# Forget gates from fp32 tokens in four column groups, and a fourth query slab split earlier

### What is the reference?

```python
z = h @ w_in + b_in
qa, ka, va, qb, kb, vb, fb, ga, gb = jnp.split(z, offs, axis=-1)   # fb: 8 columns
log_f = log_sigmoid(fb)            # its running sum is added to the scores of the second attention
oa = sliding_window_attention(...) ; ob = forgetting_attention(..., log_f)
y = (sigmoid(ga) * (oa @ w_pa) + sigmoid(gb) * (ob @ w_pb)) @ w_o
h = layer_norm(ALPHA * h + y)
q = h @ w_q                        # 2048 query columns: the product-key search
sc = einsum('chpd,hpkd->chpk', q, sub_keys); top 16 of 128 per half, then top 16 of 256
out = layer_norm(ALPHA * h + sum over the chosen experts of gelu(h . u) * g * v)
```

### Which lines change?

The slab of forget gates is no longer one of the projection slabs (18 instead of 19). Its eight columns are loaded by themselves as `w_f`, unsplit, and TensorE multiplies them in plain fp32 with the unsplit tokens `xT`: four products of 132 tokens a step, each into its own group of 32 output partitions. VectorE gathers the four groups into `logf` before the first projection is read. The early loop now takes three slabs of queries, the third of which came behind it before. In the feature loop the fourth query slab's high part is made at block 4 and its low part at block 5; both came behind the loop before. Hunks that only rename an offset (the biases of the later gates) and declare names are left out.

```diff
@@ -39,7 +39,9 @@
 GATE_SCALE = 2.0 ** 15
 
 RING = 4
-N_PROJ = 19
+N_PROJ = 18
+B_GATE = N_PROJ + 1
+QUAD = 32
 N_EARLY = 3
 N_MERGE = 24
 N_OUT = 8
@@ -271,7 +273,8 @@
             return [stack.enter_context(nc.sbuf_tensor(n, s, t)) for n, (s, t) in specs.items()]
 
 
-        cst, ncol, bcol = place(ctx, cst=([P, C_COLS], F32), ncol=([P, 4 * KT], F32), bcol=([P, N_PROJ + 16], F32))
+        cst, ncol, bcol, w_f = place(ctx, cst=([P, C_COLS], F32), ncol=([P, 4 * KT], F32), bcol=([P, B_GATE + 16], F32),
+                                 w_f=([P, KT * HEADS], F32))
         raw, hi, lo = place(ctx, raw=([P, RING, D], F32), hi=([P, RING, D], F32R), lo=([P, RING, D], F32R))
 
         with ExitStack() as s:
@@ -518,6 +522,7 @@
             sp.dma_start(cst[:, :], consts).then_inc(cst_in, 16)
             sp.dma_start(ncol[:, :], norm_cols).then_inc(cst_in, 16)
             sp.dma_start(bcol[:, :], b_cols).then_inc(cst_in, 16)
+            sp.dma_start(w_f[:, :], w_forget).then_inc(w_f_in, 16)
             for n in range(RING):
                 load(sp, n)
 
@@ -623,6 +628,7 @@
                 act.wait_ge(turned, k + 1)
                 if k >= 2:
                     act.wait_ge(hT_lo_done, k - 1)
+                    act.wait_ge(forget_mm, k - 1)
                 nc.scalar.activation(xT[:, k % 2, :], psS[:, k % 2, 0:COLS], ACT.Identity, scale=ncol[:, k:k + 1],
                                      bias=ncol[:, KT + k:KT + k + 1]).then_inc(xT_done, 1)
                 act.wait_ge(xT_done, k + 1)
@@ -631,7 +637,7 @@
                 split_hi(act, n + AHEAD)
                 if n == 1:
 
-                    act.wait_ge(z_done, 1)
+                    act.wait_ge(z_done, P // QUAD)
                     own.link(nc.scalar.activation(logf[:, 1, :], logf[:, 0, :], ACT.Abs))
                     own.link(nc.scalar.activation(logf[:, 2, :], logf[:, 1, :], ACT.Exp, scale=-1.0))
                     nc.scalar.activation(logf[:, 3, :], logf[:, 2, :], ACT.Ln, bias=one[0:HEADS, :]).then_inc(soft_done, 1)
@@ -713,6 +719,8 @@
                     nc.scalar.activation(r_tok[:, t, k * P:(k + 2) * P], sum_cols(k, t, 2), ACT.Identity,
                                          scale=rs1[:, 3, t:t + 1], bias=rs1[:, 4, t:t + 1]).then_inc(unit_act, 1)
             for k in range(KT):
+                if k == 4:
+                    split_hi(act, FIRST_PQ + AHEAD)
                 act.wait_ge(unit_turned, k + 1)
                 gain, shift = ncol[:, 2 * KT + k:2 * KT + k + 1], ncol[:, 3 * KT + k:3 * KT + k + 1]
                 nc.scalar.activation(hT_hi[:, k, 0:SEQ], unit_bank(k), ACT.Identity, scale=gain,
@@ -724,7 +732,8 @@
             for q in range(N_PQ + 1):
                 if q < N_PQ:
                     n = FIRST_PQ + q
-                    split_hi(act, n + AHEAD)
+                    if q >= 1:
+                        split_hi(act, n + AHEAD)
                     act.wait_ge(slab_used, n + 1)
                     if q >= 2:
                         act.wait_ge(sc_mm, q - 1)
@@ -898,29 +907,34 @@
 
 
 
+            dve.wait_ge(forget_mm, KT)
+            each = COLS * QUAD // P
+            for b in range(P // QUAD):
+                rows = slice(b * QUAD, b * QUAD + HEADS)
+                V.tensor_scalar(logf[:, 0, b * each:(b + 1) * each], psT[rows, 0:each], bcol[rows, 0:1], None,
+                                ALU.add).then_inc(z_done, 1)
+            dve.wait_ge(z_done, P // QUAD)
+            own.mark(V.tensor_scalar(logf[:, 4, :], logf[:, 0, :], 0.0, None, ALU.min))
+
             for n in range(N_PROJ):
+                c = n + 1
                 split_lo(dve, n + AHEAD)
                 dve.wait_ge(slab_used, n + 1)
-                bias = bcol[:, n:n + 1]
+                bias = bcol[:, c:c + 1]
 
                 def halves(v):
                     return v.rearrange("p (b c) -> p b c", b=2)
 
-                whole = psT[:, :] if n == 0 else psS[:, n % 2, :]
-                square = banks[5 + n] if 1 <= n < N_EARLY else psS[:, n % 2, 0:SEQ]
+                whole = psS[:, n % 2, :]
+                square = banks[5 + n] if n < N_EARLY else psS[:, n % 2, 0:SEQ]
                 ps = halves(whole)[:, :, 0:HALF]
-                if n == 0:
-                    V.tensor_scalar(halves(logf[:, 0, :]), ps[0:HEADS], bias[0:HEADS, :], None, ALU.add).then_inc(z_done, 1)
-                    dve.wait_ge(z_done, 1)
-                    V.tensor_scalar(logf[:, 4, :], logf[:, 0, :], 0.0, None, ALU.min).then_inc(evacuated, 1)
-                    continue
-                if 1 <= n <= 4 or 7 <= n <= 10:
-                    dst = (qaT[:, n - 1, :] if n <= 4 else qbT[:, n - 7, :])
+                if 1 <= c <= 4 or 7 <= c <= 10:
+                    dst = (qaT[:, c - 1, :] if c <= 4 else qbT[:, c - 7, :])
                     V.tensor_scalar(dst, square, bias, HD ** -0.5, ALU.add, ALU.mult).then_inc(evacuated, 1)
                 else:
-                    dst = kaT[:, :] if n == 5 else vT[:, 0, :] if n == 6 else (
-                        kbT[:, n - 11, :] if n <= 14 else vT[:, n - 14, :])
-                    if n == 5 or 11 <= n <= 14:
+                    dst = kaT[:, :] if c == 5 else vT[:, 0, :] if c == 6 else (
+                        kbT[:, c - 11, :] if c <= 14 else vT[:, c - 14, :])
+                    if c == 5 or 11 <= c <= 14:
 
                         V.tensor_scalar(dst[:, 0:META], ps[:, 1, HALF - META:], bias, None, ALU.add)
                         V.tensor_scalar(dst[:, META:META + HALF], ps[:, 0, :], bias, None, ALU.add)
@@ -931,7 +945,6 @@
                 if n == 3:
 
                     dve.wait_ge(soft_done, 1)
-                    dve.wait_ge(evacuated, 1)
                     own.mark(V.memset(logf[:, 1, :], 1.0))
                     own.link(V.tensor_tensor(logf[:, 4, :], logf[:, 4, :], logf[:, 3, :], ALU.subtract))
                     own.link(V.tensor_tensor_scan(logf[:, 5, SEQ:COLS], logf[:, 1, SEQ:COLS], logf[:, 4, SEQ:COLS],
@@ -1075,6 +1088,8 @@
                 dve.wait_ge(h_done, k + 1)
                 V.tensor_tensor(hT_lo[:, k, 0:SEQ], acc[:, k, :], hT_hi[:, k, 0:SEQ].bitcast(F32),
                                 ALU.subtract).then_inc(hT_lo_done, 1)
+                if k == 5:
+                    split_lo(dve, FIRST_PQ + AHEAD)
                 if k in (1, 2):
                     for t in range(NBLK):
                         unit_piece(KT - 3 + k, t, 1)
@@ -1271,7 +1286,8 @@
                         top_second(k)
 
             for q in range(N_PQ):
-                split_lo(dve, FIRST_PQ + q + AHEAD)
+                if q >= 1:
+                    split_lo(dve, FIRST_PQ + q + AHEAD)
                 dve.wait_ge(pq_hi_done, q + 1)
                 if q >= 2:
                     dve.wait_ge(sc_mm, q - 1)
@@ -1425,15 +1441,19 @@
                          ident[0:META, 0:META]).then_inc(turned, 1)
                 if k >= 1:
                     j = k - 1
+                    pe.wait_ge(xT_done, k)
+                    if j == 0:
+                        pe.wait_ge(w_f_in, 16)
+                    each = COLS * QUAD // P
+                    for b in range(P // QUAD):
+                        last = mm(psT[b * QUAD:b * QUAD + HEADS, 0:each], w_f[:, j * HEADS:(j + 1) * HEADS],
+                                  xT[:, j % 2, b * each:(b + 1) * each], start=j == 0, stop=j == KT - 1)
+                    last.then_inc(forget_mm, 1)
                     pe.wait_ge(hT_lo_done, k)
                     for n in range(N_EARLY):
                         if j == 0:
                             pe.wait_ge(lo_done, n + 1)
-                        halves = [slice(0, HALF), slice(HALF, COLS)] if n == 0 else [slice(0, SEQ)]
-                        for b, cols in enumerate(halves):
-                            out_ap = banks[4 + b][:, 0:HALF] if n == 0 else banks[5 + n]
-                            last = slab(n, n, out_ap, lambda k: hT_hi[:, k, cols], lambda k: hT_lo[:, k, cols],
-                                        [(j, j)], ends=(j == 0, j == KT - 1))
+                        last = slab(n, n, banks[5 + n], tokens, tokens_lo, [(j, j)], ends=(j == 0, j == KT - 1))
                         if j == KT - 1:
                             last.then_inc(slab_used, 1)
             pe.wait_ge(xT_done, KT)
@@ -1444,7 +1464,7 @@
                 if n == N_EARLY + 2:
                     pe.wait_ge(bias_in, 64)
                     mm(psO[0:HEADS, 0, 0:3 * P], relb[:, :], buck[:, :], start=True, stop=True).then_inc(w_mm, 1)
-                if 1 <= n <= 4 or 7 <= n <= 10:
+                if 1 <= n + 1 <= 4 or 7 <= n + 1 <= 10:
                     last = slab(n, n % RING, psS[:, n % 2, 0:SEQ], tokens, tokens_lo, all_k)
                 else:
 
@@ -1800,7 +1820,7 @@
     ga = fb + HEADS
     gb = ga + D
     win = a["w_in"][0]
-    pick = np.concatenate([np.arange(fb, fb + P)] + [np.arange(qa + h * HD, qa + (h + 1) * HD) for h in order] +
```

(11 more changed lines are left out.)

### Where does the old version spend its time?

The page is one execution under the profiler, slowest core; times in us unless marked ns, Lnnn a source line. Parts: engine busy times, 40 slices in busy tenths (PEclk is TensorE's granted clock), DMA queues, the critical chain, the costliest instruction groups (busy, mean ns, idle before and its releaser), DMA issues. The chain is left out here.

```text
span 1662.0 us, 26871 instructions
## 1 busy us (share of the span) xinstructions
PE 1613.9 (97%) x9824; PEld 1493.8 (90%) x9824; DVE 1333.4 (80%) x2851; ACT 739.9 (45%) x1299; POOL 457.9 (28%) x314
## 2 busy tenths in 40 slices
PE   6999999999799999999999999999999999999996
PEld 5897766688688999999999999999999999999996
DVE  4434656565568899999999989769899999899898
ACT  5314644441433535676676744433333333333331
POOL 0000000000011050431233243423555554466650
PEclk9999999999899999999999999999999999999998
DMA  4561111123154487998999899999999999999991
GB/s 148 130 202 39 52 51 51 39 89 102 40 160 133 157 328 240 316 342 280 331 316 337 301 378 306 376 410 368 409 399 407 408 408 405 407 403 405 406 403 69
DMA packets 185442, 438.48 MB, mean 264 GB/s; under 512 B 17832, under 2 KB 102000, under 8 KB 182880
## 3 DMA queue, kind: packets, MB, share of 16 engines
q1 hardware_dynamic: 73872, 227.43, 37.7%
q0 software_dynamic: 44080, 161.06, 26.3%
q10 hardware_dynamic: 67360, 48.28, 8.8%
HBM read 380.57 MB, written 56.13 MB: 263 GB/s over the span
## 5 line engine op out<-in xcount | busy, mean ns | idle before, releaser
L487 PE MATMUL psS<-hT_lo,hi 128*128 128x368 f32 (+2 forms) x1456 | 500.8, 344 | 2.4 <-DVE hT_lo L1076 1.7
L488 PE MATMUL psS<-hT_hi,lo 128*128 128x368 f32 (+2 forms) x1456 | 491.7, 338 | 0.0
L478 DVE TENSOR_TENSOR lo<-raw,hi 128x1024 fp32r<-128x1024 f32 x323 | 394.5, 1222 | 120.3 <-ACT hi L474 118.9
L489 PE MATMUL psS<-hT_hi,hi 128*128 128x368 f32 (+2 forms) x1456 | 489.6, 336 | 0.0
L474 ACT ACTIVATE hi<-raw 128x1024 fp32r<-128x1024 f32 x323 | 340.0, 1053 | 146.4 <-PE psS L489 98.9
L596 POOL DMA_INDIRECT gat<-in_u_rows,idx x144 | 217.3, 1509 | 386.0 <-DVE gat L1253 213.8
L487 PEld LDWEIGHTS psS<-hT_lo,hi 128*128 128x128 f32 x1456 | 273.7, 188 | 26.2 <-issue 11.7
L596 POOL DMA_INDIRECT gat<-in_v_exp,idx x144 | 224.0, 1555 | 233.7 <-DVE gat L1253 151.7
L489 PEld LDWEIGHTS psS<-hT_hi,hi 128*128 128x128 f32 x1456 | 274.0, 188 | 12.0
L488 PEld LDWEIGHTS psS<-hT_hi,lo 128*128 128x128 f32 x1456 | 273.9, 188 | 9.5
L815 ACT ACTIVATE act_hi<-act_t 128x368 fp32r<-128x368 f32 x128 | 65.6, 513 | 287.0 <-DVE act_t L1304 287.0
(11 more groups left out here) (324 smaller groups left out, 2644.1 us busy)
## 6 DMA issues: line engine op xcount, KB each, us to landing
raw<-in_u_exp SPq DMA_DIRECT2D x128, 512.0 KB, 5.8
raw<-in_v_exp SPq DMA_DIRECT2D x128, 512.0 KB, 12.1
gelu_dram<-gelu ACTq DMA_DIRECT2D x128, 184.0 KB, 5.8
gates_dram<-gates ACTq DMA_DIRECT2D x92, 256.0 KB, 6.2
gel_in<-gelu_dram SPq DMA_DIRECT2D x128, 184.0 KB, 13.3
raw<-in_w_merge SPq DMA_DIRECT2D x24, 512.0 KB, 3.5
gate_even<-gates_dram SPq DMA_DIRECT2D x8, 1472.0 KB, 14.3
gate_odd<-gates_dram SPq DMA_DIRECT2D x8, 1472.0 KB, 12.6
```

Source lines behind the costliest of these rows:

```text
L478: nc.vector.tensor_tensor(lo[:, n % RING, :], raw[:, n % RING, :], hi[:, n % RING, :].bitcast(F32), ALU.subtract).then_inc(lo_done, 1)
L487: nc.tensor.matmul(out_ap, w_h, x_l, start=start, stop=False)
L488: nc.tensor.matmul(out_ap, w_l, x_h, start=False, stop=False)
L489: return nc.tensor.matmul(out_ap, w_h, x_h, start=False, stop=stop)
```

### How long did it take before?

| | before |
|---|---|
| time, median of 3 runs | 1664.61 us (1664.49 to 1665.13) |
| profiled execution: its time; its span | 1664.09 us; 1662.0 us |
| granted TensorE clock, mean | 0.992 of full |
| busy share PE / DVE / ACT / POOL | 97% / 80% / 45% / 28% |
| TensorE's wait for `hT_lo` ahead of the first step of the early loop | 1.19 us |
| a step of the early loop, start to start (25.95 to 28.87 us) | 2.92 us |
| TensorE's granted clock, 456 to 462 us | 0.73 |
| start to start of an attention value product of two passes, 64 columns of weights (L1531, 161.88 to 162.24 us) | 0.36 us |
| ScalarE's wait ahead of a block in the feature loop | 1.05 to 1.12 us |
| VectorE's wait ahead of the later blocks there | 1.81 to 1.88 us |

### What did the forecast say?

TensorE was taken to bound the kernel at both places; +0.5 us for the first part and a 3.9 us gain for the second sum to -3.4 us, 1661.2 us, 8 times in 10 between 1657.0 and 1666.0.

### Faster or slower?

| | before | after |
|---|---|---|
| time, median of 6 runs | 1664.96 us (1664.49 to 1668.23) | 1659.96 us (1657.18 to 1660.94) |
| profiled execution: time; span | 1664.09; 1662.0 us | 1659.90; 1657.7 us |
| first product of the fifth of the 19 old slabs (the fourth of the 18 new ones) | 47.83 us | 44.99 us |
| first turn of the feature loop | 428.15 us | 425.39 us |
| first subkey product | 462.74 us | 456.78 us |

A forecast was written before the change was run, and what follows sets the result against it.

The forecast's parts named there:

- The fourth query slab: Behind the feature loop: the 2.17 us wait for the low part goes and nine products take 2.1 us, not 3.75; gain 3.9 us.
- The price of the gates: Early loop: four small fp32 products a step cost TensorE 0.75 us, 6.0 us in all, about 0.5 of it in a wait.
- the forecast's way to a slower kernel: Gate groups don't overlap and each two-pass product costs 0.36 us: gates cost 11.5 us, kernel about 1666.7 us.
- The new wait behind the early loop: VectorE's four gate reads and minimum precede the fourth slab's low-part split, so TensorE waits a new 0.8 us.
- The first part as a whole: Early loop: forget slab removed, gates and new wait added, -5.8 + 5.5 + 0.8 = +0.5 us, about even.
- All of it reaches the end: Behind both places TensorE is busy for nearly all of the span, so time saved at either should reach the end.

### Why was the prediction right in its sum, and where a step of it was wrong?

The forecast was 1661.2 us, 3.4 us faster; measured were 1659.96 us, 5.0 us faster by the medians, within the range given. The main cause of the gain is the fourth query slab: with its two splits inside the feature loop, TensorE no longer waits 2.17 us for the low part and no longer runs the nine products behind the wait at half rate. From the start of the loop's last product to the first subkey product it is 5.8 us in the five profiles with the earlier split and 9.8 us in the three without it, 4.0 us. With that part of the change alone the kernel was 2.7 us faster (ratio 0.9984, 0.9974 to 0.9994). The gates give another 2.3 us on TensorE's timeline: with them alone the feature loop began at 425.88 instead of 428.15 us, though the whole kernel with the gates alone was not clear of the noise (ratio 0.9994, 0.9985 to 1.0003).

- **The fourth query slab, forecast 3.9 us: right.** 4.0 us were measured in the stage behind the loop, with and without the gates. The forecast took the 2.17 us wait and the half-rate products behind it for one cost, and both went: products of that slab start 0.23 us apart from its first one. The whole stretch from the loop's first turn on got 3.2 us shorter in one execution of the change and 4.1 in the other, since the loop's own start at half rate lasted longer in the first. The room in the loop was read rightly too: ScalarE's split of 1.05 us filled the wait ahead of block 4, VectorE's of 1.22 us the one ahead of block 6.
- **The price of the gates, forecast 0.75 us a step, 5.5 us in all: wrong, this step of the sum failed.** The scaling from the one fp32 product of the trace (0.74 us for 384 columns) left everything open between 0.25 us, all groups at once, and 1.02 us, one after the other, and the forecast took a value between the two that no row supported. Measured, the four products hold TensorE for 0.35 us, and a step is 0.31 us longer, 2.1 us for the seven steps that count. Overlap is what makes it so: with three of the four products put into the same output partitions the same eight passes took 0.77 us instead of 0.35, and the kernel 1661.75 instead of 1659.96 us. The same 0.35 us excludes the forecast's way to a slower kernel, in which each of the four products would have taken 0.36 us by itself. The Trainium skill, "TensorE: Matmul & The Clock Gate", section "Measured speedup vs the span model", has products in different column groups run side by side, three of them 2.38 times as fast as in turn; this trace agrees in direction for fp32 products of two passes, 0.77 against 0.35 us where three of the four share one group.
- **The new wait behind the early loop, forecast 0.8 us: right in its mechanism, somewhat larger.** TensorE waited 1.01 us. The forecast let the four reads start at once; VectorE first waited 0.73 us, since the last gate products begin only behind the step before (41.28 us). With the split made ahead of the reads the wait was gone.
- **The first part as a whole, forecast 0.5 us slower: wrong in sign, through the gates.** The first projection slab that both kernels multiply behind the loop begins at 44.99 instead of 47.83 us: 5.6 us for the slab that no longer stands behind the loop (42.27 to 47.83 us before), less 2.1 us for seven steps of gates, less 1.2 us from the end of the loop to the next slab, makes 2.3 us. The other 0.5 us is luck: the first step's gates fell wholly into a wait that was there before, and the step got shorter because TensorE came to full rate earlier in this execution. With the gates alone it did not, and the lead was 2.3 us; in the second execution of the change full rate came later, and the lead at the feature loop was 1.1 us.
- **All of it reaches the end: wrong for 1.5 us in some executions.** The lead was 6.0 us at the first subkey product and 4.5 at the first gelu, because TensorE's clock fell to 1.2 GHz for eleven products of the first u slab, behind a wait of 0.69 us that is in every profile. A second execution of the change without this drop took 1657.48 us. The two parts give 2.3 and 4.0 us where they act, and 1.0 and 2.7 us in the times of the kernels that have one of them; the profiles of both lose 1.5 us at the u stage and 0.5 to 1.0 us in the feature loop, but how many of their executions do so was not measured. That the forecast's sum came within 1.6 us of the measured gain is partly luck: the overpriced gates and this loss have opposite signs.

Open: the drop stood in five of six profiles of kernels with the change or a part of it and in neither of two of the kernel before. Whether that is chance or hangs on when the u stage starts, the runs don't tell.

### What carries over to other kernels?

An operand that is needed right behind a loop should be made inside it, where its engines wait: 2.2 us of wait on TensorE cost 4.0 us here, as half rate followed. A product with few weight columns is worth taking out of a full slab if its columns can be spread over column groups: the groups, not the small weights, make it cheap. When such a product hands many small reads to another engine, put the operand that the next stage waits for ahead of those reads: that order removed the 1.0 us wait of TensorE. The kernel's median was then 1658.25 instead of 1659.96 us, a difference that the scatter of the runs doesn't clear.

### What did the runs show of the hardware?

- The clock's level isn't the same from execution to execution at the same instruction. Early in the kernel it is read from the spacing of products, since the granted clock of the profile stands at 1.00 from 18 to 24 us in both. In two profiles of the same changed kernel, the spacing of products of 512 columns fell from 0.43 to 0.23 us at 21.4 us in the one and only behind the turns, at about 24 us, in the other; the first slab behind the loop then started at 44.99 and 46.55 us, and 0.4 us of that difference was there before the first product. The Trainium skill, "TensorE: Matmul & The Clock Gate", section "What's actually happening", says that the activity is looked at on a schedule that does not begin with the kernel, so that the point of change varies from run to run; these two profiles agree that it varies, from 7.8 to about 10 us after the first product.
- A wait of 0.69 us on TensorE, behind some 80 us at 2.4 GHz in which it stood idle for at most 0.2 us, was followed by 1.2 GHz for about 3 us in five profiles (0.31 us between products of 368 columns instead of 0.17) and by no drop in three. The wait of 2.17 us behind the feature loop was followed by half rate in all three profiles that have it (granted clock 0.73 from 456 to 462 us in the kernel before). The times of the kernel with the early split alone lie in two groups, 1658.3 to 1659.8 us (three runs) and 1662.4 to 1663.7 us (six); what parts them is not shown.
- The first product of the full array behind the small fp32 ones is followed after 0.33 us instead of 0.23 (26.08 to 26.41 us). That is no price of the column groups: the kernel before has the same 0.1 us behind its turns, where the first product of 264 columns is followed after 0.22 us instead of 0.12 (25.95 to 26.17 us).
